# A residual block with a state-space and a recurrent mixer: the pair order of the prefix tiles, small weight conversions, outputs by chunk

## The diff under test

In the S tiles TensorE computes the gates of a pair ahead of the x columns behind them, ScalarE takes the next tile's first pair in before the last exponentials, and `lru_exps` is split so that other work can stand between the exponentials and the roots (`lru_roots`). The norm of two chunks of the tile after next is made at the end of a period, and TensorE transposes the first of them there. GpSimd converts two weight groups after each kept pair in place of eight after the third. The H tile gets a list of its own (`last_tile`: the old order with the norm's first two chunks already there; not shown). In the own tiles the last half projection stands behind the first chunk of the output projection, and the last norm and the outputs are made chunk by chunk (`down_out`).

```diff
+        def w_out(ti, j, w0, w1):
+            pe.wait_ge(*on("mg_add", ti, 7, 1 if j in (2, 3) else 0))
+            if j in (2, 3):
+                pe.wait_ge(*on("mg_add", ti, 6, 1))
...
@@ -611,16 +608,16 @@
-        def prefix_tile(ti, mode):
+        def prefix_tile(ti):
             nx = ti + 1

-            B_T(ti, 6)
+            B_T(ti, 7)
             lx_ahead(ti, 0)
+            norm_T(1, nx, 1, 6)
             ri(ti, 2)
-            norm_T(1, nx, 0, 6)
+            norm_T(1, nx, 2, 7)
             ri(ti, 3)
-            for j in range(1, NJ):
-                norm_T(1, nx, j, (6, 7, 4, 5)[j])
+            norm_T(1, nx, 3, 4)

             xb_kept(nx, 0)
             xs_T(ti, 0, 4)
@@ -630,33 +627,53 @@
             ri(ti, 5)
             xs_T(ti, 2, 4)
             xs_T(ti, 3, 5)
-            if mode == "S":
-                dt_in(nx, 4)
-            else:
-                for h in range(2):
-                    k, w = weights(ti, "z", h)
-                    z_chunk(ti, 3, h, k, w, 6 + h)
-                sums(ti, 4)
+            dt_in(nx, 4)

             xb_kept(nx, 1)
             state_in(ti, 0)
+            ri(ti, 6)
             lx_ahead(ti, 2)
+            ri(ti, 7)
             xb_kept(nx, 2)
+            xb_kept(nx, 3)
+
+            decays(nx, 2)
+            xb_kept(nx, 4)
+            ri(nx, 0)
+            lx_ahead(ti, 3)
+            xb_kept(nx, 5)
+            ri(nx, 1)
+            norm_T(1, nx + 1, 0, 6)
...
@@ -771,11 +788,17 @@
                 projections(ti, m, pw, 3 - m % 2)
                 tally.same(("w_free", pk), ("mp", ti, m))
             pk, pw = weights(ti, "mp", 3)
-            for a in range(2):
-                for m in (6, 7):
-                    half_projections(ti, m, a, pw, (3 if a == 0 else 1) - m % 2)
-            tally.same(("w_free", pk), ("mp", ti, 7, 1))
-            w_out(ti)
+            for a, m in ((0, 6), (0, 7), (1, 6)):
+                half_projections(ti, m, a, pw, (3 if a == 0 else 1) - m % 2)
+            k0, w0 = weights(ti, "wo", 0)
+            k1, w1 = weights(ti, "wo", 1)
+            for j in wo_chunks(ti):
+                w_out(ti, j, w0, w1)
+                if j == 0:
+                    half_projections(ti, 7, 1, pw, 0)
+                    tally.same(("w_free", pk), ("mp", ti, 7, 1))
...
         ri(0, 0)
         lx_kept(0, 1)
         ri(0, 1)
+        norm_T(1, 1, 0, 6)
         for ti, mode in enumerate(MODES):
-            if mode == "F":
-                own_tile(ti)
-            else:
-                prefix_tile(ti, mode)
+            {"S": prefix_tile, "H": last_tile, "F": own_tile}[mode](ti)


     def act_program(act):
...
-            if then_next:
-                lx_in(ti, p + 1)
+
+        def lru_roots(ti, p):
+            both = (2 * p, 2 * p + 1)
...
-        def prefix_tile(ti, mode):
+        def prefix_tile(ti):
             nx = ti + 1
-            lx_next(ti, 0)
+            lx_in(ti, 1)
             lru_exps(ti, 0)
+            norm_out(1, nx, 0)
+            lru_roots(ti, 0)
+            norm_out(1, nx, 1)
             lx_cast(ti, 1)
             xb_out(ti, 4)
             xb_out(ti, 5)
             lru_gate(ti, 2)
+            norm_out(1, nx, 2)
+            lru_gate(ti, 3)
+            norm_out(1, nx, 3)
+
+            lx_in(ti, 2)
+            lru_exps(ti, 1)
+            lru_roots(ti, 1)
+            xb_in(nx, 0)
+            lx_cast(ti, 2)
+            lru_gate(ti, 4)
+            lx_in(ti, 3)
+            lru_gate(ti, 5)
+
+            lru_exps(ti, 2)
+            lru_roots(ti, 2)
+            dt_out(nx)
+            xb_in(nx, 1)
+            lx_cast(ti, 3)
+            xb_out(nx, 0)
+            lru_gate(ti, 6)
+            xb_out(nx, 1)
+            lru_gate(ti, 7)
+
+            lx_in(nx, 0)
+            lru_exps(ti, 3)
+            xb_in(nx, 2)
+            lru_roots(ti, 3)
+            xb_in(nx, 3)
+            decays_out(nx)
+            lx_cast(nx, 0)
+            for j in range(NJ):
+                norm_in(1, nx + 1, j)
+            norm_r(1, nx + 1, range(NJ))
+            xb_in(nx, 4)
+            xb_out(nx, 2)
+            lru_gate(nx, 0)
+            xb_in(nx, 5)
+            xb_out(nx, 3)
+            lru_gate(nx, 1)
...
@@ -1231,11 +1270,12 @@
                 for j in DOWN_J:
                     act.wait_ge(*on("dn", ti, h, 2, j))
                     square(bank[4 * h + j], 512, Q_D + 4 * h + j, "a_ffn", ("dn_q", ti, h, j), D)
+                    if h == 1:
+                        act.wait_ge(*on("dn_s", ti, j))
+                        rstd(S_D + j, R_DN + j, 1, C_EPS, "a_ffn", "dn_r", ti, j)
                 if h == 0 and ti + 1 < NT:
                     dt_out(ti + 1)
                     decays_out(ti + 1)
-            act.wait_ge(*on("dn_s", ti))
-            rstd(S_D, R_DN, NJ, C_EPS, "a_ffn", "dn_r", ti)
...
+        def down_out(ti, j):
+            dve.wait_ge(*on("dn_r", ti, j))
+            dve.wait_ge(*on("dn_w", ti, 1, j))
+            for h, dw in ((0, dw0[j]), (1, dw1(j))):
+                xs = x_tok[j][:, h * 512:(h + 1) * 512]
+                STT(xs, dw, stat[:, R_DN + j:R_DN + j + 1], xs, ALU.mult, ALU.add).then_inc(*up("v_ffn", "out", ti, j))
...
-        def prefix_tile(ti, mode):
+        def prefix_tile(ti):
             nx = ti + 1
             lru_ix(ti, 0)
             B_out(ti)
-            lx_next(ti, 0)
+            lx_conv(ti, 1)
             xb_conv(ti, 5)
             lru_b(ti, 0)
             lru_scan(ti, 0)
-            for j in range(NJ):
-                norm_h(1, nx, j)
+            norm_h(1, nx, 2)
+            norm_h(1, nx, 3)

             lru_ix(ti, 1)
-            lx_next(ti, 1)
+            lx_conv(ti, 2)
             lru_b(ti, 1)
             lru_scan(ti, 1)
-            next_xb_conv(nx, 0)
-            for j in range(3):
+            xb_conv(nx, 0)
+            for j in range(NJ):
                 xs_decay(ti, j)
-            if mode == "S":
-                xs_decay(ti, 3)
-                dt_bias(nx)
+            dt_bias(nx)

             lru_ix(ti, 2)
-            lx_next(ti, 2)
-            next_xb_conv(nx, 1)
+            lx_conv(ti, 3)
+            xb_conv(nx, 1)
             state(ti, 0)
             lru_b(ti, 2)
             lru_scan(ti, 2)
-            if mode == "S":
-                dt_a(nx)
-            next_xb_conv(nx, 2)
-            if mode == "H":
-                xs_decay(ti, 3)
-                split(ti)
+            dt_a(nx)

             lru_ix(ti, 3)
-            lx_next(ti, 3)
-            next_xb_conv(nx, 3)
+            lx_conv(nx, 0)
+            xb_conv(nx, 2)
             lru_b(ti, 3)
             lru_scan(ti, 3)
-            next_xb_conv(nx, 4)
-            if mode == "S":
-                decays(nx)
-                return
+            xb_conv(nx, 3)
+            xb_conv(nx, 4)
+            decays(nx)
+            norm_h(1, nx + 1, 0)
+            norm_h(1, nx + 1, 1)
...
@@ -1632,9 +1690,8 @@
                 lru_y(ti, r)
             for m in range(6):
                 merge(ti, m)
-            for a in range(2):
-                for m in (6, 7):
-                    half_merge(ti, m, a)
+            for a, m in ((0, 6), (0, 7), (1, 6), (1, 7)):
+                half_merge(ti, m, a)
...
@@ -1676,16 +1733,13 @@
                 dt_bias(ti + 1)
                 dt_a(ti + 1)
                 decays(ti + 1)
-            for j in DOWN_J:
+            for i, j in enumerate(DOWN_J):
                 dve.wait_ge(*on("dn_q", ti, 1, j))
+                TT(stat[:, S_D + j:S_D + j + 1], stat[:, Q_D + j:Q_D + j + 1], stat[:, Q_D + NJ + j:Q_D + NJ + j + 1], ALU.add).then_inc(*up("v_ffn", "dn_s", ti, j))
                 TT(dw1(j), bank[4 + j], rowb[:, R_PN2 + 512:R_PN2 + 1024], ALU.mult).then_inc(*up("v_ffn", "dn_w", ti, 1, j))
-            TT(stat[:, S_D:S_D + NJ], stat[:, Q_D:Q_D + NJ], stat[:, Q_D + NJ:Q_D + 2 * NJ], ALU.add).then_inc(*up("v_ffn", "dn_s", ti))
-            dve.wait_ge(*on("dn_r", ti))
-            for j in DOWN_J:
-                dve.wait_ge(*on("dn_w", ti, 1, j))
-                for h, dw in ((0, dw0[j]), (1, dw1(j))):
-                    xs = x_tok[j][:, h * 512:(h + 1) * 512]
-                    STT(xs, dw, stat[:, R_DN + j:R_DN + j + 1], xs, ALU.mult, ALU.add).then_inc(*up("v_ffn", "out", ti, j))
+                if i > 0:
+                    down_out(ti, DOWN_J[i - 1])
+            down_out(ti, DOWN_J[-1])
...
         decays(0)
+        norm_h(1, 1, 0)
+        norm_h(1, 1, 1)
...
@@ -1837,20 +1890,24 @@
             if mode != "F":
                 if mode == "S":
                     before_s(ti + 1)
-                else:
-                    convert(len(todo))
+                    lru_keep(ti, 0)
+                    convert(2)
+                    lru_keep(ti, 1)
+                    before_l(ti + 1)
+                    convert(2)
+                    lru_keep(ti, 2)
+                    convert(2)
+                    lru_keep(ti, 3)
+                    convert(2)
```

(176 more changed lines are left out.)

## The program it belongs to

```python
h   = RMSNorm_pre(x)
u   = h @ W_in            # z | ssd x,B,C | dt | lru gate | lru x | merge gates
y_a = SSD mixer: silu(conv4(x,B,C)), chunked scan, D skip, norm(y * silu(z))
y_b = gelu(gate) * h_lru, where
      xc = conv4(lru x);  r, i = sigmoid(xc @ Wr), sigmoid(xc @ Wi)   # 16 blocks of 64
      a  = exp(-8 r softplus(-lam));  h_lru[t] = a h_lru[t-1] + sqrt(1-a*a) i xc
m   = sigmoid(g_a) * (y_a @ P_a) + sigmoid(g_b) * (y_b @ P_b)
x   = x + RMSNorm_post(m @ W_out)
h   = RMSNorm_pre2(x)
x   = x + RMSNorm_post2(GeGLU(conv3(h @ W_up)) @ W_down)
```

## Where the time went without the edit

| | |
|---|---|
| time, median of 3 runs | 1774.19 us (1772.88 to 1776.12) |
| the profiled execution | 1768.42 us; its slowest core's span 1766.8 us |
| spans of the 8 cores | 1759.8 to 1766.8 us |
| busy share | PE 83%, VectorE 74%, ScalarE 63%, GpSimd 8% |
| chain that ended last | PE 52%, ScalarE 17%, issue 16%, VectorE 12% |
| 150 to 200 us (a prefix stretch) | PE 26.90, VectorE 35.07, ScalarE 44.48 us busy, granted clock 0.73 |
| 300 to 350 us (a prefix stretch) | PE 37.54, VectorE 39.88, ScalarE 32.20 us busy, granted clock 0.81 |

### One profiled run, no edit

The page is one execution under the profiler, slowest core; times in us unless marked ns, Lnnn a source line. Parts: engine busy times, 40 slices in busy tenths (PEclk is TensorE's granted clock), DMA queues, the critical chain, the costliest instruction groups (busy, mean ns, idle before and its releaser), DMA issues.

```text
span 1766.8 us, 26932 instructions; the slowest of 8 cores (1759.8 to 1766.8 us)
## 1 busy us (share of the span) xinstructions
PE 1461.3 (83%) x8830; PEld 759.2 (43%) x8830; DVE 1301.1 (74%) x1987; ACT 1104.4 (63%) x2051; POOL 140.5 (8%) x229
## 2 busy tenths in 40 slices
PE   3665657654798989999889899998989998898997
PEld 2232323222354457744445544444554444445443
DVE  2776868777489658838995795789659758975982
ACT  2868778685379555525993654489466537963641
POOL 5021121201000100000001000000100000000000
PEclk9877777876799999999999999999999999999998
DMA  9999999999622423354225245522424551234332
GB/s 208 122 242 110 140 109 140 133 147 196 217 94 98 153 111 127 138 190 167 96 73 190 98 189 181 177 98 89 171 97 164 194 191 49 113 131 162 144 149 90
DMA packets 81966, 251.21 MB, mean 142 GB/s; under 512 B 5666, under 2 KB 52130, under 8 KB 60452
## 3 DMA queue, kind: packets, MB, share of 16 engines
q1 hardware_dynamic: 33988, 210.66, 33.8%
q0 software_dynamic: 47840, 38.83, 20.7%
HBM read 274.67 MB, written 47.19 MB: 182 GB/s over the span
## 4 chain that ended last, share of the span: by engine, by line
PE 52%; ACT 17%; issue 16%; DVE 12%; DMA 2%; POOL 1%; ACTq 0%; DVEq 0%; SPq 0%; POOLq 0%
PE ps_pair L361 16%; PE ps_pair L690 15%; PE ps_pair L811 8%; ACT s_gen L842 5%; DVE s_gen L1278 4%; PE ps_pair L445 3%; PE ps_pair L687 3%; ACT s_junk L842 2%; PE ps_pair L562 2%; ACT L842 2%; DVE s_gen L1275 2%; DVE s_ssm_state L1275 1%; ACT s_xcb L842 1%; DVE s_ybuf L1275 1%; DVE s_x_tok L1278 1%
## 5 line engine op out<-in xcount | busy, mean ns | idle before, releaser
L1278 DVE SCALAR_TENSOR_TENSOR s_gen<-ps_pair,s_cvec,s_gen 128x509 f32<-128x509 f32 (+2 forms) x720 | 486.3, 741 | 62.5 <-ACT s_edge L842 59.8
L361 PE MATMUL ps_pair<-s_hT,s_slot 128*128 128x512 bf16 (+1 forms) x1664 | 377.1, 384 | 21.9 <-ACT s_gen L842 8.8
L842 ACT ACTIVATE s_gen<-ps_pair,s_cvec 128x512 f32<-128x512 f32 x304 | 219.5, 773 | 171.4 <-PE ps_pair L690 67.8
L690 PE MATMUL ps_pair<-s_hT,s_slot 128*128 128x512 bf16 (+1 forms) x1296 | 258.4, 362 | 12.7 <-ACT s_hT L842 12.7
L361 PEld LDWEIGHTS ps_pair<-s_hT,s_slot 128*128 128x128 bf16 x1664 | 160.5, 99 | 225.2 <-issue 49.9
L690 PEld LDWEIGHTS ps_pair<-s_hT,s_slot 128*128 128x128 bf16 x1296 | 128.4, 99 | 140.3 <-issue 13.6
L811 PE MATMUL ps_pair<-s_slot,s_regA 128*128 128x512 bf16 x768 | 169.8, 379 | 5.8 <-DVE s_gen L1278 4.8
L842 ACT ACTIVATE s_junk<-ps_pair 128x512 bf16<-128x512 f32 (+2 forms) x49 | 36.4, 743 | 172.7 <-PE ps_pair L562 89.5
L842 ACT ACT_TABLE_LOAD x91 | 116.8, 1283 | 38.6 <-DVE s_gen L1278 13.4
L842 ACT ACTIVATE s_gen<-s_gen,s_cst 128x512 f32<-128x512 f32 x192 | 136.1, 774 | 0.4
L361 PE MATMUL ps_pair<-s_regB,s_slot 128*128 128x512 bf16 (+2 forms) x576 | 129.2, 377 | 8.2 <-DVE s_ssm_state L1275 3.0
(11 more groups left out here) (199 smaller groups left out, 2038.2 us busy)
## 6 DMA issues: line engine op xcount, KB each, us to landing
s_slot<-wscr SPq DMA_DIRECT2D x160, 1024.0 KB, 6.1
s_x_tok<-x SPq DMA_DIRECT2D x36, 512.0 KB, 9.0
wscr<-w_up POOLq DMA_DIRECT2D x12, 1024.0 KB, 89.4
out<-s_x_tok SPq DMA_DIRECT2D x16, 512.0 KB, 3.1
wscr<-w_down POOLq DMA_DIRECT2D x6, 1024.0 KB, 99.3
s_gen<-x SPq DMA_DIRECT2D x12, 512.0 KB, 5.9
s_slot<-w_in POOLq DMA_DIRECT2D x4, 1024.0 KB, 39.1
wscr<-w_in POOLq DMA_DIRECT2D x4, 1024.0 KB, 61.6
```

The source lines that it names most:

```text
L361: mm = pe.do.matmul(out, w[:, kc, co:co + 128], act_T[:, kc, cs], start=(kc == 0), stop=(kc == 7))
L690: mm = pe.do.matmul(pair[pr][:, k, ts], w[:, kc, co:co + 128], hT[:, kc, ts], start=(kc == 0), stop=(kc == 7))
L842: return act.do.activation(out=out, in_=in_, func=func, **kw)
L1278: return dve.do.scalar_tensor_tensor(out=out, in0=a, scalar=s, in1=b, op0=op0, op1=op1)
```

## Timing with the edit

The edit hardly moved the run time (-0.28%).

The changed kernel takes 1769.41 us (median of 11 runs) against 1773.83 us for the kernel before, run beside it (11 runs). The ratio is 0.9972, with a 95% interval of 0.9962 to 0.9981: about 5 us shorter.

A forecast was written before the change was run, and what follows sets the result against it. It took no engine of the prefix to be full, ScalarE and VectorE waiting for each other in turn, so list order counts. Terms: -5 + 4 - 5 - 1, about 7 us less: 1767 us, between 1744 and 1780.

The forecast's parts named there:

- The end of the kernel: Behind TensorE's last matmul: with outputs by chunk, about one chunk's work is left before the last output update, 5 us less.
- The three inner boundaries: Between the own tiles: VectorE stays the limit, so 1 us less in all.
- The moved half projection: In the own tiles: gains nothing, since the second output projection chunk has the same matmuls ahead of it.
- The first S tile: The DMA queue sets the pace; the third kept pair comes later, the wait for the fourth goes: 4 us lost on balance.
- The second and third S tile: Most of ScalarE's 10.95 us gap goes, 4 us won; norm copy ahead of casts, 2 lost; 5 us gained in all.
- The H tile: Last tile of the prefix: given no term of its own; the norm copy's 2 us loss was estimated for S tiles.
- The rival it had named: Following tiles: the queue holds GpSimd there too, some 10 us each, 1784 us; chance of a slower kernel 0.22.

## Looking back

### Why the prediction was right

The time was forecast at 7 us less and came out 4 to 5 us less (ratio 0.9972, 0.9962 to 0.9981, on a kernel before of 1773.83 us). The main cause of the measured outcome is the own tiles, the four tiles that do everything. With their part of the change alone the kernel took 1764.15 us against 1768.27, 4.1 us less (ratio 0.9966, 0.9943 to 0.9988). With the prefix part alone (the three S tiles and the H tile) it took 1766.51 us (ratio 0.9984, 0.9959 to 1.0009), no difference that can be told from none. The prediction had this split, 6 us from the own tiles and about 1 from the prefix. Term by term:

**The end of the kernel: 5 us forecast, 3.3 measured.** The mechanism was right and the size was off. The step "about one chunk's work is left behind TensorE" was too good. The last output update came 9.24 us after the last matmul before, and 5.96 us after it with the own tiles changed. Two things push the chunks back. The norm of the first chunk now puts a table load of ScalarE ahead of the second chunk's square. In the changed kernel these two squares start 2.82 us apart (1754.36 and 1757.18), and in the kernel before 1.73 (1749.85 and 1751.58), the pace at which TensorE finishes chunks: 1.1 us. And VectorE's chunks start 2.0 us apart (a sum, the product with the norm's weights in 0.68 us, two updates in 0.75 each, overlapping a little), so that the two further ones fall back by 0.27 each, 0.5 us. That makes 1.6 of the 1.7 us that are missing between 5 and 3.3; it is read from the rows, and no run took the two apart. The Trainium skill, "ScalarE: Activation LUTs", What ACT_TABLE_LOAD costs, gives about 1283 ns for a table load and about 1380 ns of drain with it. The load is seen here as 1.28 us on the chain of the changed kernel's end, after the first chunk's square. No drain of that length stands beside it: the next activation starts at its end.

**The three inner boundaries: 1 us forecast.** The own tiles alone are 4.1 us faster and the end takes 3.3 of that, which leaves about 1 us for everything else in them. This is a difference of two numbers, and less than a tile's scatter from trace to trace (up to 1.6 us), not a measurement by itself.

**The moved half projection: nothing forecast, nothing measured.** The second chunk of the output projection, for which ScalarE waits, has the same matmuls ahead of it wherever the half projection stands. From the first projection to the first matmul of the FFN it took 50.69 us without the move and 50.74 with it.

**The first S tile: 4 us lost forecast, 5.3 measured.** GpSimd issues the weight conversions, and it stood still before some of them, which is read here as a full queue. The eighth of a set could not go out before 143.77 in the kernel before, and it went out at 147.21 in the changed one. Since it now stood ahead of the copy that keeps the third pair's last column, and ScalarE took the next tile's first pair in before the last exponentials, ScalarE waited 16.73 us for that copy. With all pairs kept ahead of the conversions that tile fell from 97.6 to 83.5 us, which shows that this wait set its length.

**The second and third S tile: 5 us gained in both together forecast, 9 measured.** The mechanism was right and the sizes were too small. The gap of 10.95 us in front of ScalarE's third pair of x columns went away. What the prediction said would keep it from winning all of that is there: 4.18 us of idle time ahead of a gate that waits for VectorE's product behind the state update, and 1.94 us ahead of a late pair of columns (the sixth in order; it had spoken of the fifth). But 4 us won was too careful. Each tile got 4.4 to 4.6 us shorter although the norm copy cost what was forecast or more: ScalarE idled 4.26 us in front of it at the head of the H tile, 2.4 more than before its first copy in the kernel before, and with the copy moved behind the third gate these tiles got another 3.4 and 3.5 us shorter. Worked back from these, 7 to 8 us were won in each tile, and 2.4 to 3.5 lost.

**The H tile: no term in the sum, 5 us lost measured.** This is the step that was left out. The H tile, the last of the prefix, has the same norm copy ahead of its casts, and the prediction counted that loss for the S tiles alone. With the copy moved, H fell from 57.4 to 50.4 us, below the 52.4 of the kernel before.

So the two wrong sizes in the prefix (4 us too little gained in two tiles, 5 us not seen in another) cancelled, and that the forecast for the prefix came out near is in part luck. The rival it had named, that the queue holds GpSimd in the following tiles as well (1784 us), did not come true: the second and third S tile got shorter by 4.4 and 4.6 us.

What the prefix could have brought is larger than what it did. Either single repair of it, the norm copy behind the third gate or the kept pairs ahead of the conversions, takes the kernel to 1755 us (ratios 0.9911 and 0.9918), with 14 us less in the prefix, of which 5 to 6 come back in the first own tile. The Trainium skill, "Trainium Kernel Development and Optimization", Key Constraints, says that DMAs issued from SyncE, ScalarE and GpSimd run on the same DMA engines and interleave. The traces fit that. The conversions go on while the own tiles' first weights are loaded, and those loads stood on the chain for 17.89 us with the prefix changed alone and for 21.89 and 22.83 us after the two repairs. These waits are most of what came back on the cores where they were read (4.0 of 4.5 us, 4.9 of 6.0). That the conversions make the loads slow was not isolated by a run.

### What to carry to other kernels

In lists that run in order, an operation that is brought forward brings its own wait with it: look in the trace for the moment at which its input is ready, not at which its engine is free, and count that in every stage that has the same list. A queue that can fill up belongs behind the last thing that somebody waits for; here, splitting its work into smaller portions between those things made a tile of 97.6 us, and one large portion behind them all a tile of 83.5. When a change has parts in different stages, time each alone before judging it: here a gain and a loss of about 10 us each stood behind a part that seemed to do nothing.

### What the runs showed of the hardware

GpSimd can be held up in issuing DMAs while older ones are under way. In the changed kernel it had issued 17 by 34 us from the start, waited 6.70 us with the next, and in the first S tile was held again for 4.31, 12.40, 8.95 and 5.63 us. The profile shows nothing that it waited for there. The wait is in GpSimd's own list, so that a copy of one column waits behind it. From the second S tile on no conversion waited more than 0.4 us in this way.

The same kernel before took 1768.27 us in the runs of the experiments and 1773.68 us beside the change, a difference as large as the effect of the change. What makes it isn't known; only ratios of runs taken side by side tell the effect.
